# A hybrid decoder step on one core: setup products, state-space rounds and the last expert block reordered

**Profile.** How to read it: one execution, slowest core, us unless ns; L and a number is a source line. 1 busy time by engine, 2 the same in 40 slices (tenths; PEclk the granted TensorE clock), 3 DMA queues, 4 the chain that set the end, 5 groups by cost and what they waited for, 6 DMA issues and landing times. The chain is left out here.

```text
span 1401.2 us, 24371 instructions
## 1 busy us (share of the span) xinstructions
PE 1177.1 (84%) x8763; PEld 747.3 (53%) x8763; DVE 621.2 (44%) x1359; ACT 237.9 (17%) x657; POOL 205.8 (15%) x416
## 2 busy tenths in 40 slices
PE   5799999999999699787799999988976777567674
PEld 3675676676666455555566666554533433334342
DVE  2246645655654566433300000147754645445444
ACT  1122332232232144322100000110000000000001
POOL 3024423432432412111010000000000000000001
PEclk9799999999999899899999999989987879878887
DMA  7043352344332221435394647449999999999993
GB/s 211 21 106 94 90 153 66 112 129 121 96 90 64 70 60 37 130 114 177 105 301 108 137 107 282 180 158 422 425 425 426 426 425 426 426 426 426 426 427 138
DMA packets 163358, 300.00 MB, mean 214 GB/s; under 512 B 19650, under 2 KB 147106, under 8 KB 150994
## 3 DMA queue, kind: packets, MB, share of 16 engines
q1 hardware_dynamic: 160402, 294.52, 58.7%
q0 software_dynamic: 1264, 3.84, 1.1%
q10 hardware_dynamic: 1616, 0.55, 0.2%
HBM read 286.98 MB, written 11.90 MB: 213 GB/s over the span
## 5 line engine op out<-in xcount | busy, mean ns | idle before, releaser
L685 PE MATMUL psg<-stretch 128*128 128x336 f32 x512 | 159.7, 477 | 11.3 <-DVE h_sample_out L663 9.6
L685 PEld LDWEIGHTS psg<-stretch 128*128 128x128 f32 x512 | 103.6, 204 | 69.1 <-DVE h_sample_out L663 15.4
L1764 DVE TENSOR_TENSOR xtok<-xtok,psb 128x1024 f32<-128x1024 f32 (+1 forms) x99 | 117.7, 1217 | 25.0 <-PE psb L2046 25.0
L2021 PE MATMUL psb<-w_out_sb,stretch 128*32 128x256 f32 x640 | 56.6, 527 | 54.5 <-issue 32.6
L600 DVE SCALAR_TENSOR_TENSOR x_conv<-x_padded,conv_wh,x_conv 128x360 f32<-128x360 f32 x96 | 57.0, 593 | 94.5 <-ACT x_conv L541 83.6
L2046 PE MATMUL psb<-stretch,yT 32*128 32x256 f32 (+1 forms) x792 | 61.0, 407 | 30.0 <-DVE xtok L1764 27.9
L694 PE MATMUL psg<-stretch 128*128 128x256 f32 (+1 forms) x384 | 84.5, 380 | 0.0
L1613 DVE SCALAR_TENSOR_TENSOR w_merge<-w_merge,psb 128x336 f32<-128x336 f32 x16 | 7.3, 499 | 171.3 <-PE psb L1933 171.3
L1755 DVE SCALAR_TENSOR_TENSOR stretch<-stretch,psb 128x128 f32<-128x128 f32 x33 | 9.5, 286 | 165.1 <-ACT stretch L1586 165.1
L694 PEld LDWEIGHTS psg<-stretch 128*128 128x128 f32 (+1 forms) x384 | 67.3, 177 | 14.5
L2021 PE MATMUL psb<-w_merge,stretch 128*32 128x256 f32 x768 | 56.4, 459 | 21.8 <-DMA w_merge<-in_w_exp_up 21.8
(11 more groups left out here) (481 smaller groups left out, 1927.1 us busy)
## 6 DMA issues: line engine op xcount, KB each, us to landing
w_gate_up<-in_w_exp_gate SPq DMA_DIRECT2D x11, 2048.0 KB, 31.4
w_gate_up<-in_w_exp_up SPq DMA_DIRECT2D x11, 2048.0 KB, 36.1
w_down<-in_w_exp_down SPq DMA_DIRECT2D x11, 2048.0 KB, 37.3
w_merge<-in_w_exp_gate SPq DMA_DIRECT2D x11, 2048.0 KB, 32.1
w_merge<-in_w_exp_up SPq DMA_DIRECT2D x11, 2048.0 KB, 37.8
w_merge<-in_w_exp_down SPq DMA_DIRECT2D x11, 2048.0 KB, 39.2
stretch<-in_w_exp_down SPq DMA_DIRECT2D x10, 2048.0 KB, 33.5
w_out_sb<-in_w_exp_gate SPq DMA_DIRECT2D x10, 2048.0 KB, 27.4
```

Of the source, the lines that this page charges most:

```text
L685: mm = pe.matmul(ps[m][:, 0:T], wg[:, k, P * m:P * m + P], S["xnT"][:, k, :], start=(k == 0), stop=(k == KT - 1))
L1764: return v.tensor_tensor(x, x, sc[0:r, :, c:c + 256], ALU.add)
L2021: mm = pe.matmul(ph[h][32 * j:32 * j + 32, :], xg[x][:, k, :], w_gu[w][:, :, k, P * j:P * j + P], start=(k == 0), stop=(k == KT - 1))
```

**Timings so far.**

| | us |
|---|---|
| time, median of 3 runs | 1406.28 (1403.79 to 1407.74) |
| profiled execution, its own time | 1403.12 |
| its span in the trace | 1401.2 |
| setup, 0 to 76: PE busy | 51.95 |
| state-space rounds, 76 to 480: PE busy | 377.25 |
| attention, 480 to 697: PE busy | 182.71 |
| merge and router, 697 to 929: PE busy | 231.03 |
| experts and end, 929 to 1402: PE busy | 334.18, DMA busy share 0.95, 400 GB/s |

**Computes.**

```python
u = rmsnorm(h, norm1_g) @ w_in
z, xbc, dt_raw, q, k, v, f_raw, gate_s, gate_a = jnp.split(u, splits, axis=-1)
xbc = jax.nn.silu(causal_dwconv(xpad, conv_w, conv_b))
xs, bm, cm = jnp.split(xbc, [D_INNER, D_INNER + SSD_GROUPS * D_STATE], axis=-1)
dt = jax.nn.softplus(dt_raw.astype(jnp.float32) + dt_bias)
A = -jnp.exp(a_log.astype(jnp.float32))
y, ssm_state = ssm_run(xs, dt, A, bm, cm)          # h_t = exp(dt_t A) h_{t-1} + dt_t B_t x_t^T, y_t = C_t h_t
y = y + d_skip[:, None] * xs
y = grouped_rmsnorm(y * jax.nn.silu(z), ssd_norm_g)
logf = jax.nn.log_sigmoid(f_raw.astype(jnp.float32) + b_forget)
o = attn_run(q, k, v, logf)                        # forgetting attention, paged past for the 8 sequences
mix = jax.nn.sigmoid(gate_s) * (y @ w_ssd_br) + jax.nn.sigmoid(gate_a) * (o @ w_attn_br)
h = h + mix @ w_out
h = h + hier_moe(rmsnorm(h, norm2_g), ...)         # top-1 group of 4, top-2 of its 8 experts
```

**Patch.** In setup the dt and forget columns become one weight of 48 columns whose product runs ahead of the key/value products, into another bank; the small parameter rows are loaded by SyncE with a count of their own; GpSimd's row scaling runs before its last masks; two copies of the convolution states move from VectorE to ScalarE. The per-sequence decays are made from two products with a matrix of ones instead of sixteen with a repeated dt. In the rounds GpSimd makes the end-weighted rows of all tiles first, then the dt rows, then the skip rows; the state products of the first two tiles are issued between the transposes of the old states; the channel products, sequence states and transposed rows move to other banks, so that the first channel product of a round waits for no sequence state. In the experts the gather moves to another bank; the last block splits its gate and up product by arrival of each weight, and the rows of the two last blocks go to banks of their own (the third tile in two banks more). The end's mean squares move from GpSimd to VectorE, and two stores go to ScalarE's queue. The semaphores of the state-space phase are cleared in attention.

```diff
-        w_dt = tsb("w_dt", [P, KT, 32])
-        w_kvf = tsb("w_kvf", [P, KT, 528])
+        w_dtf = tsb("w_dtf", [P, KT, 48])
+        w_kv = tsb("w_kv", [P, KT, 512])
...
-        dta_rep = tsb("dta_rep", [NS, NH, HP])
+        dta_seq = tsb("dta_seq", [NS, 2, 16, 8])
...
-            sp.dma_start(w_dt[:, :, :], win[:, :, C_DT:C_DT + 32]).then_inc(w_in_ready, 16)
-            sp.dma_start(w_kvf[:, :, :], win[:, :, C_K:C_K + 528]).then_inc(w_in_ready, 16)
...
+            sp.dma_start(w_dtf[:, :, 0:32], win[:, :, C_DT:C_DT + 32]).then_inc(w_dtf_in, 16)
+            sp.dma_start(w_dtf[:, :, 32:48], win[:, :, C_K + 512:C_K + 528]).then_inc(w_dtf_in, 16)
+            sp.dma_start(w_kv[:, :, :], win[:, :, C_K:C_K + 512]).then_inc(w_kv_in, 16)
+            for n, o, w in (("dt_bias", 0, 32), ("b_forget", 32, 16), ("a_log", 48, 32), ("d_skip", 80, 32)):
+                sp.dma_start(brow[:, o:o + w], A[n][0, :].partition_broadcast(P)).then_inc(brow_in, 16)
+
+            sp.wait_ge(w_kv_in, 16)
...
+            pool.memset(ss[:, 3:4], 1.0).then_inc(consts, 1)
+            for t, r in enumerate(ROWS):
+                pool.wait_ge(ssq, t + 1)
+                pool.tensor_scalar(ss[0:r, t:t + 1], ss[0:r, t:t + 1], 1.0 / D, EPS, ALU.mult, ALU.add)
+                pool.drain()
+                pool.tensor_tensor(ss[0:r, t:t + 1], ss[0:r, t:t + 1], S["mhalf"][0:r, 0:1], ALU.pow).then_inc(rstd_ok, 1)
+
...
-            for i, (n, w) in enumerate((("dt_bias", 32), ("a_log", 32), ("d_skip", 32), ("b_forget", 16))):
-                act.dma_start(brow[:, 32 * i:32 * i + w], A[n][0, :].partition_broadcast(P)).then_inc(par_in, 16)
-            act.wait_ge(x_in, 80)
             for t, r in enumerate(ROWS):
+                act.wait_ge(x_in[t], (32, 16, 32)[t])
                 act.activation(xsq[0:r, :], S["xtok"][0:r, t, :], ACT.Square,
                                accum_out=ss[0:r, t:t + 1]).then_inc(ssq, 1)
                 act.drain()
-            act.wait_ge(par_in, 160)
...
-            v.tensor_copy(dta_rep[:, :, :], bc(S["dta"][0:NS, 2, :].unsqueeze(2), [NS, NH, HP])).then_inc(dt_ok, 1)
+            for q in range(2):
+                i = v.tensor_tensor(dta_seq[:, q, :, :],
+                                    bc(S["dta"][0:NS, 2, :].rearrange("k (a q) -> k q a", q=2)[:, q, :].unsqueeze(2),
+                                       [NS, 16, 8]),
+                                    bc(S["seg8"][:, :].unsqueeze(1), [NS, 16, 8]), ALU.mult)
+            i.then_inc(dt_ok, 1)
+
+            for t, r in enumerate(ROWS):
...
         def _(pe):
             pe.wait_ge(consts, 1)
-            pe.wait_ge(par_in, 160)
-            pe.transpose(ps[6][:, 0:64], rows64[:, :], S["ident"][0:64, 0:64])
-            pe.transpose(ps[6][:, 64:192], convw_rows[:, :], S["ident"][:, :]).then_inc(par_ps, 1)
...
                     mm.then_inc(tr_ps, 1)
-            pe.wait_ge(w_in_ready, 32)
-            pe.wait_ge(tr_ev, 6)
-            pe.wait_ge(par_ev, 2)
+            pe.wait_ge(w_dtf_in, 32)
+            pe.wait_ge(sc_ev, 1)
+            for t, r in enumerate(ROWS):
+                pe.wait_ge(tr_ev, 2 * t + 2)
+                for k in range(KT):
+                    mm = pe.matmul(ps[7][0:r, 64 * t:64 * t + 48], S["xnT"][:, k, COL[t]:COL[t] + r], w_dtf[:, k, :],
+                                   start=(k == 0), stop=(k == KT - 1))
+            mm.then_inc(dt_ps, 1)
+            pe.wait_ge(w_kv_in, 16)
+            pe.wait_ge(par_ev, 1)
             for t, r in enumerate(ROWS):
                 for k in range(KT):
-                    mm = pe.matmul(ps[4 + t][0:r, :], S["xnT"][:, k, COL[t]:COL[t] + r], w_kvf[:, k, 0:512],
+                    mm = pe.matmul(ps[4 + t][0:r, :], S["xnT"][:, k, COL[t]:COL[t] + r], w_kv[:, k, :],
                                    start=(k == 0), stop=(k == KT - 1))
                 mm.then_inc(kv_ps, 1)
-                for w, c0, c1 in ((w_dt, 0, 32), (w_kvf, 512, 528)):
...
 
             pe.wait_ge(dt_ok, 2)
-            le = [S["tri_le"], S["tri_le"], S["tri_le2"]]
-            gt = [S["tri_gt"], S["tri_gt"], S["tri_gt2"]]
-            tot = [S["ones"], S["ones"], S["tailrow"]]
-            for t, r in enumerate(ROWS):
-                da = S["dta"][0:r, t, :]
-                pe.matmul(ps[0][0:r, 32 * t:32 * t + 32], le[t][0:r, 0:r], da, start=True, stop=True)
-                pe.matmul(ps[1][0:r, 32 * t:32 * t + 32], gt[t][0:r, 0:r], da, start=True, stop=True)
-                mm = pe.matmul(ps[2][:, 32 * t:32 * t + 32], tot[t][0:r, :], da, start=True, stop=True)
-            mm.then_inc(cum_ps, 1)
-            for a in range(16):
-                mm = pe.matmul(ps[3][:, 8 * a:8 * a + 8], dta_rep[:, 2 * a:2 * a + 2, :], S["seg8"][:, :],
-                               start=True, stop=True)
+            da = S["dta"][:, 0:2, :].rearrange("k t h -> k (t h)")
+            pe.matmul(ps[0][:, 0:64], S["tri_le"][:, :], da, start=True, stop=True)
+            pe.matmul(ps[1][:, 0:64], S["tri_gt"][:, :], da, start=True, stop=True)
+            pe.matmul(ps[2][:, 0:64], S["ones"][:, :], da, start=True, stop=True)
+            da = S["dta"][0:80, 2, :]
+            pe.matmul(ps[0][0:80, 64:96], S["tri_le2"][:, :], da, start=True, stop=True)
+            pe.matmul(ps[1][0:80, 64:96], S["tri_gt2"][:, :], da, start=True, stop=True)
+            pe.matmul(ps[2][:, 64:96], S["tailrow"][:, :], da, start=True, stop=True).then_inc(cum_ps, 1)
+            for q in range(2):
+                mm = pe.matmul(ps[3][64 * q:64 * q + 64, 0:128], S["ones"][0:NS, 0:64],
+                               dta_seq[:, q, :, :].rearrange("k a s -> k (a s)"), start=True, stop=True)
             mm.then_inc(cum_ps, 1)
...
+        chan = [ps[i] for i in (7, 0, 1, 2)]
+        hs = [ps[i] for i in (0, 1, 2, 4)]
+        yt = [ps[6], ps[3]]
...
+                def by_head(dst, t, r, by):
+                    return pool.tensor_tensor(dst[0:r, t, :].rearrange("k (h p) -> k h p", h=4),
+                                              tok[0:r, t, 0:256].rearrange("k (h p) -> k h p", h=4),
+                                              bc(by.unsqueeze(2), [r, 4, HP]), ALU.mult)
+
                 for t, r in enumerate(ROWS):
                     pool.wait_ge(tok_ev, 3 * g + t + 1)
-                    x4 = tok[0:r, t, 0:256].rearrange("k (h p) -> k h p", h=4)
-                    for dst, by in ((xdt, S["dt"][0:r, t, bass.ds(4 * g, 4)]),
-                                    (xw, S["w_end"][0:r, t, bass.ds(4 * g, 4)]),
-                                    (dx, S["dskip"][0:r, bass.ds(4 * g, 4)])):
-                        i = pool.tensor_tensor(dst[0:r, t, :].rearrange("k (h p) -> k h p", h=4), x4,
-                                               bc(by.unsqueeze(2), [r, 4, HP]), ALU.mult)
-                    i.then_inc(x_ok, 1)
+                    by_head(xw, t, r, S["w_end"][0:r, t, bass.ds(4 * g, 4)]).then_inc(xw_ok, 1)
+                for t, r in enumerate(ROWS):
+                    by_head(xdt, t, r, S["dt"][0:r, t, bass.ds(4 * g, 4)]).then_inc(xdt_ok, 1)
+                for t, r in enumerate(ROWS):
+                    by_head(dx, t, r, S["dskip"][0:r, bass.ds(4 * g, 4)]).then_inc(dx_ok, 1)
                 pool.tensor_tensor(bm[:, :, :], bc(tok[0:64, 2, 256:384].unsqueeze(1), [NS, NSEQ, N]),
                                    bc(S["seg8"][:, :].unsqueeze(2), [NS, NSEQ, N]), ALU.mult).then_inc(b_ok, 1)
...
                     v.drain()
+                    v.wait_ge(hs_ps, 2 * g + a + 1)
                     for b in range(2):
-                        v.wait_ge(hs_ps, 4 * g + 2 * a + b + 1)
                         i = v.tensor_tensor(hso[:, a, 4 * b:4 * b + 4, :], hso[:, a, 4 * b:4 * b + 4, :],
-                                            ps[(2 * a + b)][:, :].rearrange("p (s n) -> p s n", n=N), ALU.add)
+                                            hs[2 * a + b][:, :].rearrange("p (s n) -> p s n", n=N), ALU.add)
                     i.then_inc(hs_ev, 1)
                 for t, r in enumerate(ROWS):
                     v.wait_ge(y_rs, 3 * g + t + 1)
                     v.tensor_scalar(y[0:r, t, :], y[0:r, t, :], yss[0:r, t:t + 1], None, ALU.mult).then_inc(y_n, 1)
             v.wait_ge(cv_ps, 1)
-            v.tensor_copy(cvo[:, 0:4, :], ps[4][:, :].rearrange("p (a n) -> p a n", n=P)).then_inc(cv_ev, 1)
+            v.tensor_copy(cvo[:, 0:4, :], ps[7][:, :].rearrange("p (a n) -> p a n", n=P)).then_inc(cv_ev, 1)
             v.tensor_copy(cvo[:, 4:6, :], ps[5][:, 0:256].rearrange("p (a n) -> p a n", n=P))
             v.tensor_copy(cvo[0:96, 6, :], ps[5][0:96, 256:384]).then_inc(cv_ev, 1)
...
                 for m in range(4):
-                    if m % 2 == 0:
+                    if m % 2:
                         pe.wait_ge(hs_ev, 2 * g + m // 2 + 1)
                     for k in range(KT):
-                        mm = pe.matmul(ps[m][:, 0:T], wg[:, k, P * m:P * m + P], S["xnT"][:, k, :],
```

(205 more changed lines are left out.)

53 lines of the change are left out of this document (14 added, 39 removed).

**After the run.** Run time went down by 5.4%.

The changed kernel takes 1328.85 us (median of 4 runs, 1327.66 to 1331.08) against 1405.14 us (the three runs of the table before and one more); the ratio is 0.9456, with an interval of 0.9441 to 0.9471. It is faster by 76.3 us. The two profiled executions took 1403.12 and 1331.08 us, so their traces account for 72 of the 76 us.

The account below looks back on a forecast made before the run. The prediction took setup and rounds as bound by TensorE and its waits, the expert stage by the weight stream. Setup 22, rounds 16 and end 7 us sum to 45 us, giving 1361 us, range 1350 to 1374.

Parts of the forecast that it names:

- I count 16 us: State-space rounds: waits for skip rows (7.3 us in eight rounds) and sequence states (9.6 in seven) go; 16 us counted.
- Setup, forecast at 22 us: Setup: hidden dt chain, fewer small passes, smaller decay and cumulative products and a shorter first wait together win 22 us.
- The hidden dt chain: Setup: VectorE's dt chain, 7.2 us of TensorE idling, falls behind the key/value products.
- The small passes: Setup: six passes of about 1.87 us become three of that kind, 5.6 us less.
- the shorter first wait: Setup: some 2 us of the first wait of 14.1 us go, as the last small load no longer gates it.
- the stretch behind the dt chain: Setup: small decay products of 6.99 us become two, about 6 us less; cumulative products shrink by about 1 us.
- The end, forecast at 7 us: End: 5 us from the split last gate and up product, about 2 us more from adds and store queues.
- the banks and queues: End: adds that no longer wait for a bank and two store queues win about 2 us, an estimate.
- the 5 us forecast ahead of that product: End: last gate and up product, split by arrival and before the scatter, leaves the down product little wait: 5 us.
- Passing on: Expert stage: its weight stream starts after everything before it, so time won early should move the whole stream forward.

**Why the prediction was right in direction and too small.**

**Main cause.** The change is worth 76 us, and the largest part is in the state-space rounds: 40.2 us in seven rounds by the traces, and 38 to 46 us when the new state-space phase was put alone into the kernel before. TensorE sets these rounds: it was busy for 328.6 of the 345.65 us of seven. Before, it idled three times in each: 0.91 us for GpSimd's skip rows, 0.16 for VectorE's prompt state and 1.37 for VectorE's sequence states. The change takes these waits away, worth 25.8 us in seven rounds, and with them a loss of clock, worth 16 us. Before, the granted clock averaged 0.93 to 0.96 in six of seven rounds, and it was 0.56 right behind the idle time at 271 us. All seven sets of channel products that followed the three idle stretches took 19.85 to 21.38 us, against 18.32 in the first round, which follows a single wait of 1.71 us. After, the clock is 1.00 from the second round on.

**The step that failed: "I count 16 us" for the rounds.** The prediction took two waits as gone, 7.3 us for the skip rows and 9.6 for the sequence states, and counted 16 us. These two were sized about right. It counted nothing for the clock and left out the third wait; both were worth much.

First, the clock, for which the sum has no term. The denser TensorE was granted more: 1.00 from the second round on, against 0.93 to 0.96 in six of seven rounds before. Filling the idle stretches of the old kernel with products that nobody reads, with no wait removed, made it 7.5 to 15 us faster (ratio 0.9920) and shortened seven rounds by 12.9 us; putting one wait back into the new kernel cost 44.5 us, of which the waits themselves were 25.7 and slower channel products 15.8. At full clock the old order runs at 46.52 us in the first round and 47.18 in the others (the pace of the filled kernel), 329.6 in seven; it took 345.65. So 16 us were lost to the clock, of which the filler got 12.9 back. Some 11 of the 16 are in the channel products; the rest is in three rounds in which the clock fell once more, starting 2 to 3 us behind the wait for the skip rows: windows of 1 us show 0.50 from 214 to 217, 313 to 316 and 412 to 415 us. The trace shows 0.56 behind idle stretches and 1.00 in the rounds without them; behind the three idles of 0.16 to 1.37 us in a round the clock fell, while behind the single one of 1.71 us it stayed at 1.00.

Second, the third wait. At full clock the old order needs 47.18 us a round and the new one 43.49: 3.69 us, 25.8 in seven rounds. The shown waits are only 2.44 a round. Most of the rest stands at the four sequence products, each of which is two records in the trace. The timeline of the kernel before (start, duration, line, count):

```profile
267.25 1.98 PE L769 MATMUL psg<-b_by_seq,x_wend 32*128 32x512 f32 x6
269.39 1.12 PE L769 MATMUL psg<-b_by_seq,x_wend 32*128 32x512 f32 x2 [0.16 <-DVE h_prompt_out L655]
271.88 4.47 PE L685 MATMUL psg<-stretch 128*128 128x336 f32 x9 [1.37 <-DVE h_sample_out L663]
```

and that of the kernel after:

```profile
222.43 1.99 PE L789 MATMUL psg<-b_by_seq,x_wend 32*128 32x512 f32 x8
224.35 7.89 PE L702 MATMUL psg<-stretch 128*128 128x336 f32 x27
```

Windows that begin with the third product, before and after, show its part alone:

```profile
268.22 1.02 PE L769 MATMUL psg<-b_by_seq,x_wend 32*128 32x512 f32 x2
```

```profile
223.40 1.02 PE L789 MATMUL psg<-b_by_seq,x_wend 32*128 32x512 f32 x4
```

In the same 1.02 us the old kernel runs the third product alone and the new one the third and the fourth side by side. The old wait for the prompt state, which shared the fourth product's bank, stood between the two: the fourth starts 1.17 us after the third (269.39 and 268.22), so a wait that is shown as 0.16 us cost 1.17 a round, 8.2 in seven. From the last start of a sequence product to the first channel product's it is 2.49 us before and 0.95 after (from the pair's start), so the wait for the sequence states cost 1.54, shown as 1.37. From the first transpose of the old states to the first product of the chunk's rows it is 4.30 and 3.33, so the wait for the skip rows cost 0.97, shown as 0.91. Together that is 3.68 of the 3.69. The two waits that the prediction named are 17.6 us of the 25.8. This split is read from the two traces; no run took one of the waits away alone. The sum for the rounds: 25.8 and 16 us, less 1.7 that the new kernel's first round loses behind its own wait of 3.0 us, are the 40.2.

**Setup, forecast at 22 us, gave 26.5.** The forecast let the dt chain run beside the key/value products, halved the small passes, shrank the decay and cumulative products and started earlier. The hidden dt chain gave 7.2 us as sized. The small passes gave 4.7 us and not 5.6, since the two of the short third tile took about 1.3 us each and not 1.87, and the shorter first wait gave 2.7 and not 2. What was missed most is the stretch behind the dt chain, and the clock is part of it. Behind the old wait of 7.2 us the decay, cumulative and forget products ran at half clock (window, length, busy time, clock):

```profile
58.40:62.00 3.60, 3.53 (x18) 0.50 0.02 3
62.00:69.00 7.00, 7.00 (x33) 0.50 0.01 2
69.00:74.20 5.20, 5.10 (x31) 0.53 0.00 0
```

In the new kernel they follow the key/value products directly:

```profile
42.00:43.50 1.50, 1.50 (x18) 1.00 0.00 0
43.50:46.40 2.90, 2.89 (x32) 1.00 0.65 212
```

That whole stretch takes 4.4 us instead of 15.6; I had given it 7 us of gain, and it was 11.2. Its last products, for the forget rows and the keys, are the same in both kernels and took 5.05 us before and 2.90 after: 2.2 us for the clock alone. In the other products clock and work changed together. With the new setup alone the time fell by 25 to 35 us and the first channel product started 27.2 us earlier; pairs of other traces put that start 22.5 to 29.4 us earlier. The half clock is read from the traces here; filling that wait was not tried.

**The end, forecast at 7 us, gave 6.5.** Up to the last down product the gain is 6.9 us. Behind it the banks and queues win 0.9 us, not 2, and the down product takes 3.22 us instead of 1.93: having waited 2.23 us for its weight it runs at a granted clock of 0.58, where the old one, behind 1.57 us, had 1.00. The end thus gained more than the 5 us forecast ahead of that product and lost 0.4 us behind it, where 2 us were forecast: that the sum is close is luck.

**Passing on.** That time won early moves the whole weight stream held: of 66.7 us at the eighth round, 65.3 arrive at the expert loads.

**What to carry to other kernels.**

Where the granted clock in a loop is below 1.00, price a short TensorE wait by what the products behind it lose as well as by its own length (here 1.5 to 3.0 us on the 18.35 us of channel products, behind 2.44 us of waits a round), and look whether another round of the same loop ran at full clock: its length shows what full clock would give (here the first, 46.52 us at 0.99). Read a wait from start to start of the products around it and compare with a place where they follow freely: here the wait between two products that could run side by side cost 1.17 us and was shown as 0.16. Filling a wait with products that nobody reads is a cheap test of whether it is the wait or the clock that costs; here it took 12.9 us off seven rounds with no wait removed.

**What the runs showed of the hardware that was not expected.**

Idle stretches of 0.91, 0.16 and 1.37 us with products between them were enough for the granted clock to fall: to 0.56 behind them in the round read closely, and all seven sets of channel products that followed were slower (19.85 to 21.38 us, not 18.32). The length of a wait alone did not tell: a single wait of 1.56 or 1.71 us ahead of the first round, soon after the clock had come back from 0.50, left it at 1.00 in three traces (18.32 us), while single waits of 2.97 to 3.68 us were each followed by a clock of about 0.50 and channel products of 19.8 to 21.3 us. Useless products in the same places (1.03 and 1.56 us) kept it at 1.00 in four of seven rounds, and at 0.97 to 0.99 in three. Nor did shown idle time tell all: in the run with one wait put back the clock was 0.50 from 22 to 26 us while TensorE is shown busy throughout, and the changed kernel's own trace has 1.00 there. So the clock was not wholly repeatable: the same setup ended its key/value products at 42 us in one run and at 46 in another, where those and the dt products took 3.3 us more.
